# Opening stage of a decoder-step kernel: x tiles issued first, small tables last, square and root of one tile together, index-key chunk ahead of the second piece

**Trace summary.** One profiled execution on the slowest core, in us unless ns is written; L12 is line 12 of the kernel. 1 busy time (PEld: TensorE's weight loads), 2 busy tenths in 40 slices (PEclk: granted clock), 3 DMA queues, 4 the chain that ended last, 5 costly groups with the idle time before them and its releaser, 6 DMA issues.

```text
span 2106.0 us, 31150 instructions
## 1 busy us (share of the span) xinstructions
PE 2017.1 (96%) x12169; PEld 1834.7 (87%) x12169; DVE 1026.3 (49%) x2214; ACT 629.3 (30%) x1124; POOL 319.7 (15%) x329
## 2 busy tenths in 40 slices
PE   6899998999999979999889999999999999999996
PEld 6699998999999778887789977999999999999995
DVE  5799992345444331555654425344324432444335
ACT  5523222222333362454443313212112112121212
POOL 3333222332312131000033220000000000000001
PEclk9999999999999899999989999999999999999998
DMA  5122332222212253444634230111011101110002
GB/s 160 36 80 82 133 102 72 90 83 72 72 52 64 71 153 116 146 144 153 238 102 149 74 143 1 61 61 60 1 60 60 61 7 55 60 60 27 35 21 93
DMA packets 143907, 174.21 MB, mean 83 GB/s; under 512 B 9464, under 2 KB 120734, under 8 KB 143262
## 3 DMA queue, kind: packets, MB, share of 16 engines
q1 hardware_dynamic: 136446, 148.66, 21.5%
q0 software_dynamic: 7328, 23.67, 3.2%
HBM read 127.90 MB, written 44.40 MB: 82 GB/s over the span
## 4 chain that ended last, share of the span: by engine, by line
PE 47%; DVE 2%; DMA 1%; ACT 0%; issue 0%; POOL 0%; DVEq 0%; ACTq 0%; POOLq 0%
PE ring L907 15%; PE ring L909 15%; PE ring L908 15%; DVE arena L2369 0%; PE lgt L1276 0%; DVE arena L2310 0%; PE ring L902 0%; DMA od_whole<-dsa_outputs 0%; DVE z_lo L2234 0%; PE ring L1228 0%; ACT od_hi L1662 0%; DMA arena<-g_final 0%; DVE arena L2220 0%; DVE arena L2347 0%; DVE arena L1814 0%
## 5 line engine op out<-in xcount | busy, mean ns | idle before, releaser
L907 PE MATMUL ring<-n_hi,piece_hi 128*128 128x352 f32 (+1 forms) x1312 | 437.3, 333 | 6.2 <-ACT arena L1340 5.4
L909 PE MATMUL ring<-n_hi,piece_lo 128*128 128x352 f32 (+1 forms) x1312 | 425.7, 324 | 0.0
L908 PE MATMUL ring<-n_lo,piece_hi 128*128 128x352 f32 (+1 forms) x1312 | 425.3, 324 | 0.0
L1340 ACT ACTIVATE arena<-ring 128x352 f32<-128x352 f32 (+8 forms) x367 | 152.5, 438 | 446.1 <-PE ring L909 322.5
L907 PEld LDWEIGHTS ring<-n_hi,piece_hi 128*128 128x128 f32 (+1 forms) x1312 | 249.4, 190 | 13.4 <-ACT arena L1340 6.2
L908 PEld LDWEIGHTS ring<-n_lo,piece_hi 128*128 128x128 f32 (+1 forms) x1312 | 249.8, 190 | 0.4
L909 PEld LDWEIGHTS ring<-n_hi,piece_lo 128*128 128x128 f32 (+1 forms) x1312 | 248.8, 190 | 0.3
L1916 DVE TENSOR_SCALAR_CACHE_REDUCE arena<-arena 128x384 uint8<-128x384 f32 (+6 forms) x224 | 190.6, 874 | 1.4 <-DVE arena L1916 0.2
L2388 POOL TENSOR_TENSOR piece_lo<-piece_whole,piece_hi 128x1024 fp32r<-128x1024 f32 (+2 forms) x48 | 109.1, 2272 | 513.2 <-ACT piece_hi L1353 513.1
L907 PE MATMUL ring<-h_hi,gate_hi 128*128 128x352 f32 x528 | 171.3, 324 | 0.0
L907 PE MATMUL ring<-h_hi,up_hi 128*128 128x352 f32 x528 | 170.3, 322 | 0.0
(11 more groups left out here) (295 smaller groups left out, 3622.7 us busy)
## 6 DMA issues: line engine op xcount, KB each, us to landing
piece_whole<-w_in SPq DMA_DIRECT2D x54, 512.0 KB, 3.6
projected_rows<-arena SPq DMA_DIRECT2D x44, 528.0 KB, 2.7
arena<-projected_rows SPq DMA_DIRECT2D x12, 1056.0 KB, 5.5
gate_whole<-w_ffn_gate SPq DMA_DIRECT2D x11, 1024.0 KB, 7.0
up_whole<-w_ffn_up SPq DMA_DIRECT2D x11, 1024.0 KB, 9.1
down_whole<-w_ffn_down SPq DMA_DIRECT2D x11, 1024.0 KB, 4.9
arena<-projected_rows SPq DMA_DIRECT2D x16, 528.0 KB, 3.5
arena<-x_prompt SPq DMA_DIRECT2D x16, 512.0 KB, 6.6
```

What stands on the lines that cost most here:

```text
L907: pe.matmul(out, lhi, rhi, start=first, stop=False)
L908: pe.matmul(out, lhi, rlo, start=False, stop=False)
L909: return pe.matmul(out, llo, rhi, start=False, stop=last)
L1340: evacuates(act.activation(dst, src, ACT.Copy, scale=scale), *key)
```

**Old kernel.**

| what | us |
|---|---|
| median of 3 runs | 2109.24 (2107.32 to 2110.75) |
| the profiled execution's own time | 2107.68 |
| its span | 2106.0 |
| PE busy in the span | 2017.1 (96%) |
| DVE, ACT, POOL busy in the span | 1026.3, 629.3, 319.7 |

**Computes.**

```python
def _rmsnorm(x, g):
    xf = x.astype(jnp.float32)
    y = xf * lax.rsqrt(jnp.mean(xf * xf, axis=-1, keepdims=True) + RMS_EPS)
    return (y * g.astype(jnp.float32)).astype(x.dtype)

h = _rmsnorm(x, g_mix)
z = h @ w_in          # split into 13 groups of columns, k_i, a_low, w_i and q_i among them
k_i = _layernorm(k_i, idx_k_g, idx_k_b)
s = jnp.einsum('bqhd,bsd->bqhs', q_i, k_i) * (IDX_DIM ** -0.5)      # index scores, then top-k
```

**Modification.** ACT's list: the square and the root of one tile now stand together, and the square of tile i+2 stands behind `norm_hi` of tile i. DVE's loop over the tiles is as it was. DMA: x tiles 1 and 2 are issued ahead of the broadcast gain and of the small tables, which follow the x tiles. PE's list: product (0, 2) ahead of (1, 1), and the transposes of the small vectors and the index pages behind those of piece 0's results (`mt`). The copies for the relative bias on DVE follow the loop over the tiles.

```diff
-            return {3: [(0, 0)], 5: [(1, 0)], 6: [(0, 1)], 8: [(1, 1), (0, 2)]}.get(i, [])
+            return {3: [(0, 0)], 5: [(1, 0)], 6: [(0, 1)], 8: [(0, 2), (1, 1)]}.get(i, [])
...
             load_x(0)
+            load_x(1)
+            load_x(2)
             sp.dma_start(grow, a["g_mix"].to_broadcast([P, D])).then_inc(grow_in, 16)
-            sp.dma_start(vrow[0:8, :], ...)      # and three more rows of small vectors, rel_bias
-            load_x(1)
-            sp.dma_start(pagetab[0:1, :], ...)
-            load_x(2)
             load(0)
             load_x(3)
             load_x(4)
+            sp.dma_start(pagetab[0:1, :], ...)
             load(1)
             for i in range(5, NT):
                 load_x(i)
+            sp.dma_start(vrow[0:8, :], ...)      # and the other small tables
...
-            pe.wait_ge(c_first, 16 * N_FIRST)
-            transposes(("vec",), [(0, vrow[0:22, :])])
+            pe.wait_ge(c_first, 16)
...
-                    if (n, g) == (1, 1):
-                        pe.wait_ge(pg_landed, 16 * DB * NPG)
-                        for k in range(4):
-                            transposes(("ps", k), ...)
...
                 transposes(("mt", c), ...)
+            pe.wait_ge(vec_in, 16 * 4)
+            transposes(("vec",), [(0, vrow[0:22, :])])
+            pe.wait_ge(pg_landed, 16 * DB * NPG)
+            for k in range(4):
+                transposes(("ps", k), ...)
             dense(1, 2)
...
             square_x(0)
+            root_x(0)
             square_x(1)
-            root_x(0)
-            act.wait_ge(c_first, 16 * N_FIRST)
-            copy_out(vec, bank("vec")[:, 0:22], "vec")
-            square_x(2)
             root_x(1)
             norm_hi(0)
-            square_x(3)
+            square_x(2)
             root_x(2)
             norm_hi(1)
             hi_piece(0)
-            square_x(4)
+            square_x(3)
             root_x(3)
             norm_hi(2)
+            square_x(4)
+            root_x(4)
             hi_piece(1)
+            norm_hi(3)
             square_x(5)
-            root_x(4)
-            norm_hi(3)
+            root_x(5)
+            norm_hi(4)
+            first_out(0, 0)
             square_x(6)
-            root_x(5)
-            square_x(7)
-            first_out(0, 0)
-            norm_hi(4)
             root_x(6)
             norm_hi(5)
+            first_out(1, 0)
+            square_x(7)
+            root_x(7)
+            norm_hi(6)
             square_x(8)
-            root_x(7)
-            first_out(1, 0)
-            norm_hi(6)
             root_x(8)
             first_out(0, 1)
             norm_hi(7)
             norm_hi(8)
+            first_out(0, 2)
             first_out(1, 1)
```

More of the change, by code:

```diff
@@ L284, in build @@
         side = {("d", 2, 1): (0, 1), ("si", 0): (2, 1), ("si", 1): (3, 1)}
-        side_full, side_evac = [sem(f"side_full{i}") for i in range(4)], [sem(f"side_evac{i}") for i in range(4)]
+        side_full, side_evac = ({i: sem(f"side_{k}{i}") for i in (0, 2, 3)} for k in ("full", "evac"))
         def plan(*key):
@@ L292, in plan_d @@
             plan("d", n, g)
-        plan("vec")
         for i in range(NT):
@@ L298, in build @@
                 plan_d(*k)
-                if k == (1, 1):
-                    for n in range(4):
-                        plan("ps", n)
         for c in range(2):
             plan("mt", c)
+        plan("vec")
+        for n in range(4):
+            plan("ps", n)
         plan_d(1, 2)
@@ L610, in build @@
         c_first, c_rest = sem("c_first"), sem("c_rest")
+        vec_in = sem("vec_in")
         x_landed = [sem(f"x_landed{i}") for i in range(NT)]
@@ L668, in build @@
         act_seq, dve_seq, pool_seq = sem("act_seq"), sem("dve_seq"), sem("pool_seq")
-        N_FIRST, N_REST = 5, 6
+        N_REST = 6
         def all_nb_out(eng):
@@ L723, in _ @@
             load_x(0)
+            load_x(1)
+            load_x(2)
             sp.dma_start(grow, a["g_mix"].to_broadcast([P, D])).then_inc(grow_in, 16)
[L725 to L729, removed]
-            load_x(1)
-            sp.dma_start(pagetab[0:1, :], a["page_table"].rearrange("(o b) g -> o (b g)", o=1)).then_inc(pagetab_in, 16)
-            load_x(2)
             load(0)
@@ L735, in _ @@
             load_x(4)
+            sp.dma_start(pagetab[0:1, :], a["page_table"].rearrange("(o b) g -> o (b g)", o=1)).then_inc(pagetab_in, 16)
             load(1)
@@ L738, in _ @@
                 load_x(i)
+            sp.dma_start(vrow[0:8, :], a["g_mix"].rearrange("l (k p) -> (l k) p", p=P)).then_inc(vec_in, 16)
+            sp.dma_start(vrow[8:16, :], a["g_ffn"].rearrange("l (k p) -> (l k) p", p=P)).then_inc(vec_in, 16)
+            sp.dma_start(vrow[16:20, :], a["b_gate"].rearrange("l (k p) -> (l k) p", p=P)).then_inc(vec_in, 16)
+            sp.dma_start(vrow[20:22, :], a["gla_norm_g"].rearrange("l (k p) -> (l k) p", p=P)).then_inc(vec_in, 16)
+            sp.dma_start(relb[0:NB, :], a["rel_bias"]).then_inc(relb_in, 16)
             sp.dma_start(arena[:, o_c128 + P:o_c128 + n128], a["c128"][:, P:n128]).then_inc(c_rest, 16)
@@ L980, in _ @@
                     dense(n, g)
-                    if (n, g) == (1, 1):
-                        pe.wait_ge(pg_landed, 16 * DB * NPG)
-                        for k in range(4):
-                            transposes(("ps", k), [(P * s, kpg[:, 4 * k + s, :]) for s in range(4)])
             for g in range(3):
@@ L988, in _ @@
                 transposes(("mt", c), [(MI * (i - i0), mT[0:MI, i * P:i * P + rows(i)]) for i in range(i0, i1)])
+            pe.wait_ge(vec_in, 16 * 4)
+            transposes(("vec",), [(0, vrow[0:22, :])])
+            pe.wait_ge(pg_landed, 16 * DB * NPG)
+            for k in range(4):
+                transposes(("ps", k), [(P * s, kpg[:, 4 * k + s, :]) for s in range(4)])
             dense(1, 2)
@@ L1427, in _ @@
             norm_hi(8)
+            first_out(0, 2)
             first_out(1, 1)
-            for n in range(4):
-                copy_out(kiS[:, 2 * n:2 * n + 2, :], bank("ps", n).rearrange("p (a b) -> p a b", a=2), "ps", n)
-            first_out(0, 2)
             hi_piece(2)
@@ L1437, in _ @@
             copy_out(kw[0:NS, NTP, :], bank("mt", 1)[0:NS, 3 * MI:4 * MI], "mt", 1)
+            copy_out(vec, bank("vec")[:, 0:22], "vec")
+            for n in range(4):
+                copy_out(kiS[:, 2 * n:2 * n + 2, :], bank("ps", n).rearrange("p (a b) -> p a b", a=2), "ps", n)
             first_out(1, 2)
@@ L1796, in _ @@
             link(v.memset(oss, 1.0))
[L1797 to L1801, removed]
             def mean_tile(i, s_sq, s_ms):
@@ L1840, in _ @@
                     split_input(i - 2)
+            v.wait_ge(relb_in, 16)
+            for h in range(DH):
+                ins = v.tensor_copy(relx[0:NB, h, :], relb[0:NB, h:h + 1].to_broadcast([NB, P]))
+            link(ins)
+            v.sem_inc(relx_done, 1)
             for c in range(2):
```

**Outcome.** The kernel now needs 0.92% more time.

The changed kernel takes 2127.41 us (median of 6 runs, 2127.03 to 2128.57) against 2109.46 us (6 runs, 2100.76 to 2110.86): 18 us slower, ratio 1.0092 with a 95% interval of 1.008 to 1.0105. The span of its profiled execution is 2125.6 us, against 2106.0.

The account below looks back on a forecast made before the run. Each tile's path through ACT and DVE bounds the opening: +5.8 us to the first product, first normalisation 1 us earlier, then +3.9, +3.5, +2.9, -0.75, +0.5; sum +14.9, less a little overlap: 2123.5 us, range 2117 to 2130.

Parts of the forecast that it names:

- The path: Opening: each tile's way through ACT and DVE, not loads alone, sets the pace; PE's delay there reaches the end undiminished.
- The length of a turn: Opening, normalisation to next normalisation: 3.5 us to the end of high copies plus 1.5 from square, 5.0 us a tile.
- The later tiles: Tiles 5 and 6 on PE: each waits for a square behind an output copy and a high copy, +3.9 and +3.5 us.
- Product (0, 2) ahead of (1, 1): PE's new order: product (0, 2) needs tile 8's split, formerly covered by (1, 1); +2.9 us with late tiles 7 and 8.
- The clock: TensorE in the new gaps: a falling clock would add 1 to 3 us, named beside the sum, not in it.
- The small terms: PE around mt: the wait before mt goes, -0.75 us; index pages moved beside small copies, +0.5 us.
- The rival: Opening: ACT and DVE catch up under PE's products, leaving 2107.2 us; chances given only for faster 0.05, within 0.2% 0.05.

**Why the prediction was right, and where its terms were off.**

The forecast was 2123.5 us with a range of 2117 to 2130 and "slower"; the measured time is 2127.41.

**The main cause.** ACT's square of tile i+2 was put behind its high copies of tile i, while DVE takes the mean of tile i+1 before it normalises tile i. That closes a circle (normalise, transpose, high copies, next square, mean, normalise) in which one tile is in work at a time: the normalisations stand 5.3 to 5.9 us apart. With ACT's new list alone in the kernel before, the time rose by 15.1 us to 2123.66. With ACT's list alone put back in the changed kernel it fell by 11.0 us to 2116.4, and with DVE's mean moved behind its normalisation, ACT's list as changed, by 9.0 us to 2118.46. Opening the circle at either end takes away about half of the loss of 18.9 us. With ACT's list put back, most of what is left is a late page table (7.8 us, below).

**The path.** The forecast held that ACT and DVE set the opening and that a delay of PE there reaches the end. Right: the first scoring product came 18.7 us later, and the span grew by 19.6. That PE is busy all the time after 100 us was not so: it was idle for 64.7 us there before (63.3 us in the last 2006 us of the changed kernel), but those waits did not shrink by the delay.

**The length of a turn.** It was put at 5.0 us and took 5.3. The transposes of a single tile take 1.97 us where the row used for the estimate had 1.10, so the second high copy waits. From the first normalisation to the first product 18.7 us were forecast and 19.9 passed (9.34 to 29.26): 0.7 us more for the three turns with the split of piece 0, and 0.5 us more behind them, where the normalisation of tile 3 took 1.72 us instead of 1.28 beside work of GpSimd. The first normalisation came 1.18 us earlier, where 1 us was forecast.

**The later tiles.** The delays at tiles 5 and 6 were put at 3.9 and 3.5 us; the marks moved by 4.2 (5.86 to 10.04) and 4.0 us (to 14.08). Right in size: the sum is 0.8 us over the forecast, and 0.8 us of it is the slower product (1, 0), counted under the clock.

**Product (0, 2) ahead of (1, 1).** This and the late tiles 7 and 8 were put at 2.9 us. From tile 7's transposes to the next product 3.3 us passed instead of 2.1, a wait of 1.48 us in it for the low part of tile 8. This term was smaller than forecast: 1.2 us.

**The clock: the step that was off.** The sum left out TensorE's clock and named 1 to 3 us beside it for gaps. Products behind waits did run at a lower granted clock: the product of 3.91 us took about 4.7 after a gap of 3.7, the next 5.05 instead of 3.69, and the last two together 9.31 instead of 7.8, at granted clocks of 0.69 to 0.83 until the last of them. That is 0.8 + 1.4 + 1.5 = 3.7 us that belonged in the sum, which then gives 2127.2. The other misses nearly cancel: +1.0 us up to the first product, +0.4 for the transposes of tile 6, +0.5 around the index pages (1.0 measured, 0.5 forecast) and -1.7 for the products' order. That the forecast of 2123.5 lies 4 us from the measured time, and no further, is luck in so far as the last of these misses makes up for the others. The Trainium skill ("TensorE: Matmul & The Clock Gate", What's actually happening) says that the throttled rate is the default state and activity releases it. This trace agrees: the products behind waits of 3.7 and 3.2 us took 4.71 and 5.05 us at granted clocks of 0.83 and 0.76, against 3.91 and 3.69 us at 1.00 in the kernel before.

**The small terms.** The wait of 0.75 us ahead of mt went, as forecast; 0.50 us came back at the index pages, where 0.5 was forecast.

**The rival.** That ACT and DVE catch up under PE's products, leaving 2107.2 us, did not happen. They could not catch up, since the square that would let them do so stands behind a copy that waits for PE: DVE waited 6.83 us ahead of the mean of tile 7, while ACT sat behind product (1, 0) for its output.

**What the prediction did not name.** The page table now comes behind x tile 4, and GpSimd fetches eight index pages, 1.15 us apart, before it makes the low part of piece 0 (fetches from 15.96 us on, against 10.09 before). In the changed kernel that part is ready at 26.5 us, before the first product could start at 29.26, so the circle hides the cost: with ACT's new list alone in the kernel before, where the table is early, the first product stands at 29.86 us, no sooner. With the circle open, the late table costs 7.8 us: 2116.4 with it late and 2108.57 with it early. The two losses overlap: 15.1 for the list alone and 7.8 for the table with the list put back are more than the whole, 18.9 us (2127.41 against 2108.54). The 3.8 us that the other changes add to the list alone (1.3 us at the first scoring product, 83.79 against 85.09) were not taken apart.

**What the parts kept are worth.** With ACT's list put back and the table early, the kernel that keeps the x tiles first, the late small tables and PE's new order takes 2108.57 us against 2108.54. Tile 4 is then at PE 1.9 us sooner than before (26.76 against 28.68), and product (0, 2) then waits 1.63 us for the low part of tile 8. At the first scoring product 0.7 us of the lead is left (65.72 against 66.38). That the wait uses up the rest fits the marks, and was not tried apart.

**What to carry to other kernels.**

Before two instructions are put side by side because they belong to one tile, look at what the other engines' lists ask for in between: if engine A's step i waits for engine B's step i+1, engine B must run that step ahead of everything that waits for A. The circle here showed as all compute engines partly idle, with the same few waits every 5.3 to 5.9 us. And a transfer of a few bytes can be the most urgent one: rank loads by what waits for them, not by size.

**What the runs showed of the hardware.**

- VectorE was held up by GpSimd. The normalisation of one tile takes 1.28 us; the one that ran in the kernel before from 19.13 us, beside GpSimd's low part of piece 0 (19.02 to 20.63), took 2.59, and the one in the changed kernel from 25.86, beside the same work (24.88 to 26.49), took 1.72. Both end 1.09 us after GpSimd's instruction, and the three of the other runs that meet it end 1.08 to 1.10 us after it (durations 1.44, 1.66 and 1.79 us). GpSimd's instruction took 1.60 or 1.61 us in all five. The Trainium skill ("SBUF — State Buffer", SBUF: two separate sides) says that the two engines share a pair of ports as an exclusive lock for a whole instruction, which a VectorE operation with two inputs in SBUF also needs against a GpSimd operation that reads SBUF; these five durations agree. It delayed tile 3 before by 1.3 us.

- A product behind a wait can run slow even where the wait is short. Behind a wait of 1.48 us product (0, 2) of the changed kernel took 5.44 us at a mean granted clock of 0.69: its first matmuls still start 0.16 us apart, and those that start 0.29 us apart come from 59.6 us on, about 1 us behind its start. Behind a wait of 5.50 us the first product took 6.26 us at 0.58 in the run with ScalarE's list alone put back; with the page table early as well it took 4.51 us at 1.00. With the table late it also started 5.0 us later (27.20 against 22.25), and so tile 4 came 6.7 us later.
- A page table of 0.1 KB issued at 10.38 us, behind five x tiles, let GpSimd start at 15.96 us; issued at 2.75 us, right behind tile 2, it let GpSimd start at 8.94 us. From issue to start it is 5.6 us in the first case and 6.2 in the second, so the later start comes from the later issue. In the changed kernel SyncE's issues of piece 0 stand ahead of it, from 3.23 to 9.02 us.
